# Weight loads of an encoder block: SyncE's queue for all, or every second place on GpSimd's queue

## Chip, cores and metric

The kernel runs on the eight cores of one Trainium2 chip. Each core computes 32 of the 256 tokens and reads every weight from its own memory; the cores exchange nothing. The metric is device time in microseconds (us) of the slowest core. In the profile PE is TensorE, PEld its weight load, DVE VectorE, ACT ScalarE, POOL GpSimd, SP SyncE.

## What is computed

One layer of an encoder block in float32, 256 tokens of width 2048, followed by a final RMSNorm. Cut to what matters:

```python
ada = silu(c) @ w_ada + b_ada            # six vectors: shift1, scale1, gate1, shift2, scale2, gate2
h   = rmsnorm(x) * (1 + scale1) + shift1
q, k, v, hq, ff, fb, i, g, ga, gb = split(h @ w_in)
A = differential_attention(rope(q), rope(k), v)        # 8 heads, over all 256 tokens
B = hgrn2(hq, ff, fb, i, g)                            # forward and backward scans, summed
x = x + gate1 * ((sigmoid(ga) * (A @ w_a) + sigmoid(gb) * (B @ w_b)) @ w_out)
h2 = rmsnorm(x) * (1 + scale2) + shift2
qp = h2 @ w_query
e, g = top_16_experts(qp, keys1, keys2)                # per token and head, of 16384 experts
x = x + gate2 * sum_k gelu(h2 . u[e_k]) * g_k * v[e_k]
out = rmsnorm(x)
```

Some 245 MB of weights and 67 MB of expert rows (u and v) go through each core once. For 32 tokens a weight is used once and not kept, so the kernel is a stream of weights with arithmetic beside it.

## The kernel before

**The ring.** Weights come into `ring`, ten chunks of 1 MiB, loaded two at a time. A pair of chunks is a *place* of 2 MiB (128 partitions of 16 KiB), so the ring holds five places. `stream` lists the 117 places in the order in which they are used, and notes for each chunk who uses it: TensorE (`pe_used`) or VectorE (`ada_used`).

**The order of the places.**

- 0 to 15: `w_ada` for scale1 and shift1, used by TensorE (L764).
- 16 to 75: eight units of `w_units`, four places each, used by TensorE (L702 for all tokens, L716 for the core's own). Behind nearly every one of them stands a place of `w_ada` (from 69 on `w_half`), which VectorE multiplies into `acc` (L1116); the units with an even number have no such place behind their fourth. Units 2 and 3, for example, are places 31, 33, 35, 37 and 38, 40, 42, 44, with `w_ada` in 32, 34, 36, 39, 41, 43 and 45.
- 76 to 83: units 8 and 9 without `w_ada` places; 84 to 91 `w_gb`; 92 to 99 the two branch weights; 100 to 107 `w_out`; 108 to 115 `w_query`; 116 the first part of `w_gate`.

**Who asks for them.** `load_place(eng, n)` has an engine wait until place n-5, which used the same room, is used up, and then issues one DMA (L364). SyncE does this for places 0 to 113 in one loop (`by_sync` is 114), GpSimd for 114 to 116. Between them SyncE also asks for `facts` and `lrow` (behind place 0), `x` (`hT`, behind place 3), and `keys` and `quarter` (behind place 102, once `ob_ready` is set). An engine's program runs in order: while it waits for one place, the next cannot be asked for.

**What GpSimd does besides.** At the start it makes constants (`ones`, `consts`), the last four of which wait for `facts`. Then it waits for `lb_ready` and makes `oml` (L421), waits for `ob_ready` and makes `sel` and `csb2` (L399, L425), asks for places 114 to 116, and then, as soon as the first expert numbers `eidx` are there, for 32 gathers of 2 MiB (L444). These use the ring's rooms and one more buffer (`rows`). VectorE forms the dots with `u` in place (L1441), TensorE sums `v` (L1067).

**Arrival.** Each room of the ring has a semaphore (`landed0` to `landed4`) that counts rounds; the places that GpSimd asks for have their own (`late0` to `late2`).

Of the kernel before, what the change touches and what calls it, by code (L numbers as in the profile page):

```python
# [51 lines left out]
RING = 10  # L52
PER = 2
# [36 lines left out]
def layer(nc, a, out):  # L90
# [18 lines left out]
    with ctx:  # L109
# [209 lines left out]
        for b in range(EARLY):  # L319
            gate_at += stream("pe_used", a["w_gate"][b])  # L320
        by_sync = own_at[WQ + 3][0] // PER

        def landed(eng, c):
            if c // PER >= by_sync:
                eng.wait_ge(S(f"late{c // PER - by_sync}"), 16)
            else:
                eng.wait_ge(S(f"landed{c % RING // PER}"), 16 * (c // RING + 1))

# [28 lines left out]
        def load_place(eng, n):  # L357

            c = PER * n
            for m in range(PER):  # L360
                if c >= RING:
                    used_up(eng, c + m - RING)
            done = f"late{n - by_sync}" if n >= by_sync else f"landed{c % RING // PER}"
            eng.dma_start(ring[:, c % RING:c % RING + PER, :, :], loads[n]).then_inc(S(done), 16)  # L364

        @block.sync
        def _(sp):
            for n in range(by_sync):
                c = PER * n
                load_place(sp, n)  # L370
                if n == 0:
                    sp.dma_start(facts[:, :], a["facts"]).then_inc(S("ld_small"), 16)
                    sp.dma_start(lrow[:, :], a["lrow"]).then_inc(S("ld_row"), 16)
                if n == 3:
                    sp.dma_start(hT[:, :, :], a["xT"]).then_inc(S("ld_x"), 16)
                if c == own_at[WO + 1][0]:

                    sp.wait_ge(S("ob_ready"), 1)
                    for t, n in ((keys, "keys"), (quarter, "quarter")):
                        sp.dma_start(t[:], a[n]).then_inc(S("ld_peer"), 16)  # L380
# [4 lines left out]
        @block.gpsimd  # L385
        def _(pool):
            pool.memset(ones[:, :], 1.0).then_inc(S("ones_set"), 1)
            pool.memset(eps[:, :], EPS).then_inc(S("ones_set"), 1)
# [29 lines left out]
            assert made[0] == CONSTS_MADE  # L418

            pool.wait_ge(S("lb_ready"), 4)  # L420
            pool.tensor_scalar(oml[:, :, :], lb[:, :, :], -1.0, 1.0, ALU.mult, ALU.add).then_inc(S("oml_ready"), 1)  # L421
            pool.wait_ge(S("ob_ready"), 1)
            where(sel[:, :], ones[0:NG, :], [[1, P]], 0, -OWN, ALU.is_ge)
# [12 lines left out]

            for n in range(by_sync, len(loads)):
                load_place(pool, n)
# [1116 lines left out]
```

## Time and profile before

| What | Value |
|---|---|
| Time, median of three runs | 962.19 us (960.72 to 963.27) |
| Time of the profiled execution | 962.11 us |
| Its span, first to last instruction, slowest core (core 3) | 960.4 us |
| Spans of the eight cores | 954.4 to 960.4 us |
| Moved by DMA on that core | 322.78 MB |
| Busy share of the span: PE, DVE, ACT, POOL | 68%, 30%, 11%, 6% |

The profiled execution was 0.08 us below the median, and 1.7 us of it lie outside the span. The profile draws the span in 40 slices of 24 us: a digit is the busy share of a slice in tenths, the DMA row is the mean of the core's 16 DMA engines, and the row below it says what they moved. DMA queues have numbers: q1 holds what SyncE asked for (the page calls it hardware_dynamic), q0 what GpSimd asked for (software_dynamic). An issue is short, since the engine only hands the transfer over; the row "DMA to landing" of a line says how long it then took until all of it had landed.

### The profile page before, as it was taken

The page shows a single profiled execution, that of the slowest core. Times are in us where ns is not written, and L with a number is a line of the kernel's source. Part 1 is how long each engine was busy: PE and PEld are TensorE (multiplying, and loading weights), DVE is VectorE, ACT ScalarE, POOL GpSimd, SP SyncE. Part 2 cuts the span into 40 slices and gives each one's busy share as a digit, 9 for nine tenths or more (in the row PEclk, how much of TensorE's full clock was granted, in tenths as well). Part 3 has the DMA queues.
Part 4 walks back from the last instruction along what each step waited for, and adds up shares of the span by engine and source line. Part 5 has one row for each costly group of instructions (what it writes and reads, how often), then busy time and mean ns, then how long its engine had stood idle before and what let it go on. Part 6 is the DMA issues. An engine that isn't in the chain of part 4 may idle for free.

```text
span 960.4 us, 7600 instructions; the slowest of 8 cores (954.4 to 960.4 us)
## 1 busy us (share of the span) xinstructions
PE 648.7 (68%) x3220; PEld 259.0 (27%) x3220; DVE 284.3 (30%) x391; ACT 108.3 (11%) x194; POOL 61.8 (6%) x63
## 2 busy tenths in 40 slices
PE   3464587889999889788788898774676334322326
PEld 0030132334443334233333364231233100000004
DVE  1002042335244316342440110000013373443342
ACT  0110020001010001001022232100122010000001
POOL 2000000000000000000000000000001222222210
PEclk8587689978788779999999978867568655556557
DMA  9999999999999999999999999999999999999994
GB/s 277 328 333 340 345 343 341 340 343 336 345 341 341 344 343 336 345 344 341 343 347 343 345 334 345 345 341 347 341 344 346 337 349 340 347 348 345 341 342 170
DMA packets 22940, 322.78 MB, mean 336 GB/s; under 512 B 2549, under 2 KB 2678, under 8 KB 2810
## 3 DMA queue, kind: packets, MB, share of 16 engines
q1 hardware_dynamic: 17002, 242.61, 74.1%
q0 software_dynamic: 5904, 79.69, 23.9%
q8 instruction: 25, 0.41, 0.2%
q14 instruction: 9, 0.07, 0.0%
HBM read 322.03 MB, written 0.26 MB: 336 GB/s over the span
## 4 chain that ended last, share of the span: by engine, by line
DMA 67%; PE 27%; DVE 4%; issue 1%; ACT 0%; SPq 0%; DVEq 0%
DMA ring<-w_units_dram 19%; DMA ring<-uv_dram,eidx 16%; DMA ring<-w_ada_dram 15%; PE ps L702 12%; DMA ring<-w_out_dram 6%; PE ps L716 5%; DMA ring<-w_gb_dram 4%; DMA ring<-w_query_dram 3%; DMA ring<-w_brb_dram 2%; PE ps L1067 2%; DVE acc L1116 2%; DVE ring L1441 1%; PE ps L732 1%; PE ps L764 1%; DMA facts<-facts_dram 1%
## 5 line engine op out<-in xcount | busy, mean ns | idle before, releaser
L702 PE MATMUL ps<-ring,hT 128*128 128x512 f32 x576 | 298.9, 678 | 54.1 <-DMA ring<-w_units_dram 53.4
L702 PEld LDWEIGHTS ps<-ring,hT 128*128 128x128 f32 x576 | 120.1, 214 | 234.6 <-issue 157.0
L1116 DVE SCALAR_TENSOR_TENSOR acc<-ring,cs,acc 128x2048 f32<-128x2048 f32 x45 | 105.8, 2351 | 122.6 <-DMA ring<-w_ada_dram 119.6
L1067 PE MATMUL ps<-ring,fa 128*32 128x512 f32 x208 | 47.1, 1043 | 87.1 <-DVE fa L1432 87.1
L1441 DVE CUSTOM_DVE_ANT_0 ring<-ring,h2rep 128x2048 f32<-128x2048 f32 x26 | 59.5, 2292 | 86.7 <-DMA ring<-uv_dram,eidx 86.7
L764 PE MATMUL ps<-ring,csb 128*32 128x512 f32 x256 | 48.3, 896 | 49.8 <-DMA ring<-w_ada_dram 48.9
L716 PE MATMUL ps<-ring,hT 128*32 128x512 f32 x448 | 64.7, 672 | 7.3 <-DMA ring<-w_gb_dram 7.3
L444 POOL DMA_INDIRECT ring<-uv_dram,eidx x26 | 43.0, 1653 | 98.3 <-PE ps L1067 77.6
L732 PEld LDWEIGHTS ps<-consts,ps_sb 128*128 128x128 f32 x224 | 35.3, 237 | 26.8 <-issue 26.7
L1067 PEld LDWEIGHTS ps<-ring,fa 128*32 128x32 f32 x208 | 8.4, 163 | 123.3 <-DVE fa L1432 102.4
L1067 PE MATMUL ps<-rows,fa 128*32 128x512 f32 x48 | 11.6, 1060 | 43.9 <-DVE fa L1432 40.3
L716 PE MATMUL ps<-ring,yT 128*32 128x512 f32 x128 | 25.7, 947 | 21.9 <-DMA ring<-w_out_dram 21.9
L732 PE MATMUL ps<-consts,ps_sb 128*128 128x32 f32 x224 | 37.1, 316 | 3.4 <-DVE ada L1128 1.5
L764 PEld LDWEIGHTS ps<-ring,csb 128*32 128x32 f32 x256 | 8.7, 141 | 86.1 <-DMA ring<-w_ada_dram 61.2
L490 ACT ACTIVATE ps_sb<-ps 128x512 f32<-128x512 f32 x28 | 16.7, 597 | 133.7 <-PE ps L716 133.4
L716 PE MATMUL ps<-ring,h2T 128*32 128x512 f32 x128 | 21.2, 809 | 12.3 <-DMA ring<-w_query_dram 10.1
L421 POOL TENSOR_SCALAR oml<-lb 128x2048 f32<-128x2048 f32 x1 | 1.9, 1897 | 419.3 <-ACT lb L571 419.3
L677 ACT ACTIVATE gel<-dots 128x2 f32<-128x2 f32 x16 | 3.3, 204 | 182.2 <-DVE dots L1441 182.2
L716 PEld LDWEIGHTS ps<-ring,hT 128*32 128x32 f32 x448 | 11.0, 115 | 39.5 <-issue 29.9
L1441 DVE CUSTOM_DVE_ANT_0 rows<-rows,h2rep 128x2048 f32<-128x2048 f32 x6 | 13.8, 2292 | 20.3 <-DMA rows<-uv_dram,eidx 20.3
L1353 DVE TENSOR_TENSOR x1T<-ps,ada 128x128 f32<-128x128 f32 x4 | 1.2, 292 | 52.1 <-PE ps L732 52.1
L716 PE MATMUL ps<-ring,obT 128*32 128x512 f32 x64 | 12.8, 938 | 5.2 <-DMA ring<-w_brb_dram 3.5
(275 smaller groups left out, 392.4 us busy)
## 6 DMA issues: line engine op xcount, KB each, us to landing
ring<-w_ada_dram SPq DMA_DIRECT2D x40, 2048.0 KB, 23.1
ring<-w_units_dram SPq DMA_DIRECT2D x40, 2048.0 KB, 23.0
ring<-w_gb_dram SPq DMA_DIRECT2D x8, 2048.0 KB, 22.5
ring<-w_out_dram SPq DMA_DIRECT2D x8, 2048.0 KB, 29.8
ring<-w_query_dram SPq DMA_DIRECT2D x6, 2048.0 KB, 27.7
ring<-w_half_dram SPq DMA_DIRECT2D x4, 2048.0 KB, 23.4
ring<-w_bra_dram SPq DMA_DIRECT2D x4, 2048.0 KB, 25.6
ring<-w_brb_dram SPq DMA_DIRECT2D x4, 2048.0 KB, 26.6
```

What stands on the lines that cost most here:

```text
L421: pool.tensor_scalar(oml[:, :, :], lb[:, :, :], -1.0, 1.0, ALU.mult, ALU.add).then_inc(S("oml_ready"), 1)
L444: pool.indirect_dma_start(out=slots[slot_of[pair % N_SLOTS]], out_offset=None, in_=a["uv"], in_offset=bass.IndirectOffsetOnAxis(ap=eidx[:, ...
L490: act.activation(dst, ps[2 + i % 2][:, :], ACT.Copy).then_inc(S("own_read"), 1)
L677: act.activation(gel[:, GROUP * g:GROUP * g + GROUP], dots[:, GROUP * g:GROUP * g + GROUP], ACT.Gelu)\
L702: mm = pe.matmul(ps[t][:, :], hT[:, 4 * j + k, P * t:P * t + P], ring[:, c % RING, k, :], start=(j == 0 and k == 0), stop=(j == 3 and k == 3))
L716: mm = pe.matmul(ps[2 + i % 2][OWN * k:OWN * k + OWN, :], lhs[:, 4 * j + k, 0:OWN], ring[:, c % RING, k, :], start=(j == 0), stop=(j == la ...
L732: mm = pe.matmul(folded[:, OWN * n:OWN * n + OWN], src[:, P * n:P * n + P], fold, start=True, stop=True)
L764: mm = pe.matmul(ps[4 + s][OWN * g:OWN * g + OWN, :], csb[:, k, :], ring[:, c % RING, g, :], start=(k == 0), stop=(k == KT - 1), tile_posi ...
L1067: mm = pe.matmul(ps[2][OWN * g:OWN * g + OWN, :], fa[:, (pair // GROUP) % 2, pair % GROUP, :], rows_of(pair, 1)[:, W * g:W * g + W], start ...
L1116: ins = dve.scalar_tensor_tensor(d, w, cs[:, k:k + 1], d, ALU.mult, ALU.add)
L1353: dve.tensor_tensor(x1T[:, at, :], folded3, ada[:, GATE1, at].unsqueeze(2).broadcast_to([P, 4, OWN]), ALU.mult)\
L1441: dve.tensor_tensor_reduce(rows, rows, h2rep[:, :], 1.0, 0.0, ALU.mult, ALU.add, dots[:, pair_n:pair_n + 1])\
```

## The change

SyncE asks for the places with an even number (0, 2, ... 116), GpSimd for those with an odd number (1, 3, ... 115). `x` goes behind place 2 on SyncE's queue. GpSimd's loads are put between its other work at four points: places 1 and 3 ahead of everything, 5 to 75 ahead of `oml`, 77 to 101 ahead of `sel`, 103 to 115 ahead of the gathers. Arrival now has ten semaphores, one for each room and asking engine. The bytes, the rooms, the uses and the waits for room are as they were.

```diff
-        by_sync = own_at[WQ + 3][0] // PER
+        def arrival(n):
+            return f"landed{n % (RING // PER)}_{'by_sync' if n % 2 == 0 else 'by_pool'}"
...
         @block.sync
         def _(sp):
-            for n in range(by_sync):
+            for n in range(0, len(loads), 2):
                 c = PER * n
                 load_place(sp, n)
...
-                if n == 3:
+                if n == 2:
                     sp.dma_start(hT[:, :, :], a["xT"]).then_inc(S("ld_x"), 16)
...
         @block.gpsimd
         def _(pool):
+            for n in (1, 3):
+                load_place(pool, n)
             pool.memset(ones[:, :], 1.0).then_inc(S("ones_set"), 1)
...
+            unit_8, out_1 = (c // PER + (c // PER + 1) % 2 for c in (all_at[8][0], own_at[WO + 1][0]))
+            for n in range(5, unit_8, 2):
+                load_place(pool, n)
             pool.wait_ge(S("lb_ready"), 4)
             pool.tensor_scalar(oml[:, :, :], lb[:, :, :], -1.0, 1.0, ALU.mult, ALU.add).then_inc(S("oml_ready"), 1)
+            for n in range(unit_8, out_1, 2):
+                load_place(pool, n)
             pool.wait_ge(S("ob_ready"), 1)
...
-            for n in range(by_sync, len(loads)):
+            for n in range(out_1, len(loads), 2):
                 load_place(pool, n)
```

What follows is the order of instructions on an engine, with what each waits for. On SyncE around units 2 and 3, before (these are places 40 to 45, one row each):

```order
L364 DMA ring<-w_units_dram 128x4096 [waits pe_used]
L364 DMA ring<-w_ada_dram 128x4096 [waits ada_used]
L364 DMA ring<-w_units_dram 128x4096 [waits pe_used]
L364 DMA ring<-w_ada_dram 128x4096 [waits pe_used]
L364 DMA ring<-w_units_dram 128x4096 [waits ada_used]
L364 DMA ring<-w_ada_dram 128x4096 [waits pe_used]
```

These rows alternate between waits for TensorE and for VectorE, and each stands behind all above it.

On SyncE at the same point now (the last two rows are places 38 to 42 and 44 to 52):

```order
L363 DMA ring<-w_units_dram 128x4096 [waits ada_used]
L363 DMA ring<-w_ada_dram 128x4096 [waits ada_used] x2
L363 DMA ring<-w_ada_dram 128x4096 [waits pe_used] x5
L363 DMA ring<-w_units_dram 128x4096 [waits pe_used] x3
L363 DMA ring<-w_units_dram 128x4096 [waits ada_used] x5
```

Places 39, 41 and 43 have left this queue.

On GpSimd at the same point now (the last two rows are places 39 and 41, and 43 to 51):

```order
L363 DMA ring<-w_ada_dram 128x4096 [waits pe_used] x8
L363 DMA ring<-w_units_dram 128x4096 [waits pe_used] x3
L363 DMA ring<-w_units_dram 128x4096 [waits ada_used] x5
L363 DMA ring<-w_ada_dram 128x4096 [waits ada_used] x2
L363 DMA ring<-w_ada_dram 128x4096 [waits pe_used] x5
```

Place 44, which waits for VectorE alone, stood behind place 43, which waits for TensorE; they are now on different engines.

On GpSimd between the constants and the first gather, before:

```order
L417 TENSOR_SCALAR consts<-consts,facts 128x128 [waits consts_made]
L421 TENSOR_SCALAR oml<-lb 128x2048 [waits lb_ready,consts_made]
L399 AFFINE_SELECT sel<-ones 4x128 [waits ob_ready]
L399 AFFINE_SELECT sel<-sel 4x128 [waits consts_made]
L425 COPY csb_90<-cs 128x512 [waits consts_made]
L364 DMA ring<-w_query_dram 128x4096 [waits pe_used] x2
L364 DMA ring<-w_gate_dram 128x4096 [waits pe_used]
L444 DMA rows_122<-uv_dram,eidx 128x4096 [waits eidx_ready]
```

Its small work stands ahead of all its loads here.

On GpSimd now, from the last places ahead of `oml` to the last ahead of the first gather:

```order
L363 DMA ring<-w_half_dram 128x4096 [waits pe_used] x2
L425 TENSOR_SCALAR oml<-lb 128x2048 [waits lb_ready]
L363 DMA ring<-w_units_dram 128x4096 [waits pe_used] x4
L363 DMA ring<-w_gb_dram 128x4096 [waits pe_used] x4
L363 DMA ring<-w_bra_dram 128x4096 [waits pe_used] x2
L363 DMA ring<-w_brb_dram 128x4096 [waits pe_used] x2
L363 DMA ring<-w_out_dram 128x4096 [waits pe_used]
L400 AFFINE_SELECT sel<-ones 4x128 [waits ob_ready]
L400 AFFINE_SELECT sel<-sel 4x128 [waits consts_made]
L431 COPY csb_90<-cs 128x512 [waits consts_made]
L363 DMA ring<-w_out_dram 128x4096 [waits pe_used] x3
L363 DMA ring<-w_query_dram 128x4096 [waits pe_used] x4
```

`oml` has moved behind the request for place 75, `sel` behind that for place 101, and place 116 (`w_gate`) has left GpSimd for SyncE.

## Rows read from the trace of the kernel before

**Rows 1.** The page: span, DMA busy share and GB/s in 40 slices.

```profile
span 960.4 us, 7600 instructions; the slowest of 8 cores (954.4 to 960.4 us)
...
DMA  9999999999999999999999999999999999999994
GB/s 277 328 333 340 345 343 341 340 343 336 345 341 341 344 343 336 345 344 341 343 347 343 345 334 345 345 341 347 341 344 346 337 349 340 347 348 345 341 342 170
```

**Rows 2.** The page: DMA queues, packets, MB, share of 16 engines' span.

```profile
q1 hardware_dynamic: 17002, 242.61, 74.1%
q0 software_dynamic: 5904, 79.69, 23.9%
```

**Rows 3.** The page: chain that ended last, by engine.

```profile
DMA 67%; PE 27%; DVE 4%; issue 1%; ACT 0%; SPq 0%; DVEq 0%
```

**Rows 4.** Core 3 by stretch: busy PE, PEld, DVE, ACT, POOL, PEclk, DMA share, GB/s.

```profile
0.00:24.00 24.00, 7.33 (x34) 1.59 (x34) 3.30 (x17) 1.50 (x2) 4.95 (x18) 0.89 0.91 277
...
264.00:288.00 24.00, 24.00 (x93) 9.89 (x93) 11.13 (x10) 4.68 (x11) 0.00 (x0) 0.81 0.98 339
...
720.00:744.00 24.00, 16.80 (x127) 8.60 (x126) 8.16 (x37) 6.08 (x12) 4.79 (x5) 0.81 0.98 340
```

**Rows 5.** Core 3, same columns: q1 alone, both queues, q0 alone.

```profile
100.00:700.00 600.00, 492.44 (x1882) 204.66 (x1886) 171.68 (x163) 78.26 (x138) 3.07 (x4) 0.84 1.00 342
706.00:730.00 24.00, 16.70 (x128) 10.41 (x120) 7.76 (x35) 5.03 (x10) 3.18 (x5) 0.79 0.99 340
744.00:904.00 160.00, 51.67 (x373) 12.18 (x376) 72.70 (x115) 8.05 (x21) 40.46 (x25) 0.57 0.99 345
```

**Rows 6.** GpSimd's load of place 114: issue in ns, and landing.

```profile
L364 POOL DMA_DIRECT2D ring<-w_query_dram x1: 761/761/761, 706.6 to 706.6; - x1
...
DMA to landing us min/median/max: 17.1/17.1/17.1
```

**Rows 7.** Landing of SyncE's two loads issued from 690 to 704.

```profile
DMA to landing us min/median/max: 30.2/31.0/31.9
```

**Rows 8.** Timeline of the gathers: start, us, engine, line, what, [idle before].

```profile
783.84 2.29 DVE L1441 CUSTOM_DVE_ANT_0 rows<-rows,h2rep 128x2048 f32<-128x2048 f32 x1 [1.52 <-DMA rows<-uv_dram,eidx]
784.61 2.33 POOL L444 DMA_INDIRECT ring<-uv_dram,eidx  x1 [10.88 <-PE ps L1067]
...
787.21 0.93 POOL L444 DMA_INDIRECT ring<-uv_dram,eidx  x1 [0.27 <-issue]
```

**Rows 9.** Chain in order of time, the start: start us, us, what.

```profile
1.25 10.39 DMA facts<-facts_dram
...
16.16 33.90 DMA ring<-w_ada_dram
```

**Rows 10.** Timeline of GpSimd from 430 to 735.

```profile
433.96 1.90 POOL L421 TENSOR_SCALAR oml<-lb 128x2048 f32<-128x2048 f32 x1 [419.35 <-ACT lb L571]
...
714.38 0.53 POOL L364 DMA_DIRECT2D ring<-w_gate_dram  x1 [5.58 <-PE ps L716]
728.38 1.02 POOL L444 DMA_INDIRECT rows<-uv_dram,eidx  x1 [13.47 <-DVE eidx L1413]
```

**Rows 11.** Timeline of VectorE: the first use of oml.

```profile
489.78 1.22 DVE L1290 TENSOR_TENSOR gx<-gx,oml 128x1024 f32<-128x1024 f32 x1
```

**Rows 12.** Timeline of SyncE: the issue of place 75.

```profile
462.79 0.33 SPq L364 DMA_DIRECT2D ring<-w_half_dram  x1
```

**Rows 13.** SyncE's issues of places 43 and 44.

```profile
274.10 0.33 SPq L364 DMA_DIRECT2D ring<-w_ada_dram  x1
274.52 0.38 SPq L364 DMA_DIRECT2D ring<-w_units_dram  x1
```

**Rows 14.** Landing of place 43, issued at 274.10.

```profile
DMA to landing us min/median/max: 12.7/12.7/12.7
```

**Rows 15.** VectorE's use of place 39, which place 44 waits for.

```profile
262.80 4.81 DVE L1116 SCALAR_TENSOR_TENSOR acc<-ring,cs,acc 128x2048 f32<-128x2048 f32 x2 [13.05 <-DMA ring<-w_ada_dram]
```

**Rows 16.** Landing of place 116, issued at 714.38.

```profile
DMA to landing us min/median/max: 26.3/26.3/26.3
```

More of the change, by code:

```diff
@@ L320, in layer @@
             gate_at += stream("pe_used", a["w_gate"][b])
-        by_sync = own_at[WQ + 3][0] // PER
+        def arrival(n):
+            return f"landed{n % (RING // PER)}_{'by_sync' if n % 2 == 0 else 'by_pool'}"
         def landed(eng, c):
[L324 to L327, printed above, removed]
+            eng.wait_ge(S(arrival(c // PER)), 16 * (c // (2 * RING) + 1))
         def used_up(eng, c):
@@ L362, in load_place @@
                     used_up(eng, c + m - RING)
-            done = f"late{n - by_sync}" if n >= by_sync else f"landed{c % RING // PER}"
-            eng.dma_start(ring[:, c % RING:c % RING + PER, :, :], loads[n]).then_inc(S(done), 16)
+            eng.dma_start(ring[:, c % RING:c % RING + PER, :, :], loads[n]).then_inc(S(arrival(n)), 16)
         @block.sync
         def _(sp):
-            for n in range(by_sync):
+            for n in range(0, len(loads), 2):
                 c = PER * n
@@ L373, in _ @@
                     sp.dma_start(lrow[:, :], a["lrow"]).then_inc(S("ld_row"), 16)
-                if n == 3:
+                if n == 2:
                     sp.dma_start(hT[:, :, :], a["xT"]).then_inc(S("ld_x"), 16)
-                if c == own_at[WO + 1][0]:
+                if c in (own_at[WO + 1][0], own_at[WO + 1][0] + PER):
                     sp.wait_ge(S("ob_ready"), 1)
```

## Prediction

> **What bounds the kernel now.** I read the page's head first, then the queues, the chain, and stretches of time. Over the span of 960.4 us the DMA row shows nine tenths or more in every slice but the last, and from the fourth slice to the last but one the rate stays between 334 and 349 GB/s, whatever the engines do [rows 1]. The two queues together hold the 16 DMA engines for 98.0% of the span, 74.1% from SyncE and 23.9% from GpSimd [rows 2]. So an engine is idle for some 19 us on average, and most of that has a place: 2.2 us in the first stretch of 24 us (share 0.91, [rows 4]) and about 12 us in the last slice (170 GB/s where 342 is usual, [rows 1]). Some 5 us are left for all the rest. The chain of waits says the same: 67% DMA, 27% PE [rows 3]. The kernel ends when its bytes are through. A change of who asks for them can move the time in three ways only: the rate, idle time of the DMA engines, or the two ends.
>
> One place is 2 MiB, 2.097 MB; at 342 GB/s [rows 5] it takes 6.1 us of all 16 engines.
>
> **The change, part by part.** The sums stand against the profiled execution: 960.4 us of span and 1.7 us around it, 962.1 us, 0.1 us below the median of the runs.
>
> *The rate.* GpSimd asks for 58 places where it asked for 3, SyncE for 59 where it asked for 114. The trace has stretches with either queue alone and one with both: 342 GB/s with q1 alone, 345 with q0 alone, 340 where both had work [rows 5]. Taken at their word, 58 places (121.6 MB) at 345 and not 342 would save 355.6 - 352.5 = 3.1 us; all 117 places (245.4 MB) at 340 would cost 721.8 - 717.5 = 4.3 us. The stretch with both is 24 us long, and slices of that length scatter from 334 to 349 [rows 1], so it is no evidence of a loss; nor are 3 GB/s between weights and gathers evidence that the queue made them. I take 0 and keep -3.1 and +4.3 as ends.
>
> *GpSimd's work.* The longer of its requests for `w_query` took 0.76 us [rows 6]; 55 more are at most 42 us on an engine that is busy 6% of the span. A request is late by that much at most if GpSimd is free. It need not be free: of two gathers asked for in a row, one took 2.33 us and ended 0.8 us after a 2.29 us operation of VectorE that had begun before it, the next took 0.93 us [rows 8]. So GpSimd may have to let VectorE finish, and a request of a place may be 2.33 - 0.93 = 1.4 us late, and behind a pair such as the 4.81 us of [rows 15] up to 4.8 us. None of it is on the path as long as an engine has other places queued: a place landed 12.7 us after its request even where the queue was short [rows 14], against 6.1 us for its own bytes. Price 0; without that cover 1.4 us for each late request.
>
> The Trainium skill (SBUF — State Buffer, "SBUF: two separate sides") speaks against this change: requests from GpSimd have their descriptors written by its own cores, which VectorE's two-port operations shut out, and it gives about 620 ns alone and 3100 ns beside a copy. By its figures 58 requests would be 58 x 2.48 = 144 us late in all if nothing covered them. The gathers of [rows 8] agree in kind (0.93 and 2.33 us); that the loads of weights are held up beside `acc` no row shows.
>
> *Work that GpSimd must pass.* `oml` ran at 433.96, when `lb` was there [rows 10]; it now stands behind place 75, requested at 462.79 [rows 12], so it ends by about 462.8 + 0.8 + 1.9 = 465.5. VectorE first reads it at 489.78 [rows 11]: 24 us of cover, price 0. `sel` and `csb2` move behind place 101 and are read in the last stage, well behind it; `lb_ready` and `ob_ready`, behind which places 77 and 103 now stand, are set before those places have room. All 0.
>
> *The start.* `facts` landed at 11.64 behind place 0 [rows 9]. With place 1 on the other queue the engines divide themselves between the two, so `facts` may come up to one place, 6.1 us, later, and with it TensorE's first matmul, GpSimd's last constants and the request for place 5. That request was made at 16.16 and landed 33.9 us later [rows 9]: 27.8 us of queue remain ahead of it. Price 0; 6.1 us if that queue were gone. `x` now shares a queue with four places and not with five, and TensorE needs it only behind six places of weights.
>
> *The order of landing.* This is the part with a sign on both sides. One queue serves place after place. Two are served side by side: place 114, asked for by GpSimd at 706.6, landed after 17.1 us, while the two that SyncE had asked for before it took 30.2 and 31.9 us [rows 6, 7]. So a place may land up to one place's time, 6.1 us, later than in one queue, because its successor is being loaded at the same time. Where TensorE waits for DMA anyway, that is absorbed. From 264 to 288 TensorE was busy for the whole 24 us and the DMA share fell to 0.98 [rows 4]: there the uses set when rooms come free, and the queue was at its shortest, 12.7 us [rows 14]. Against it stands the wait in order: place 44 was asked for at 274.52, straight after place 43 at 274.10 [rows 13], though the room that it needs was free when VectorE was done with place 39 at 262.80 + 4.81 = 267.6 [rows 15]. On two engines it can go 6.9 us earlier. I take +6.1 and -6.9 as cancelling: the trough stays at about 12 us and the 0.5 us of idle there (0.02 of 24 us) stays too. Ends: 0.5 us gained, 6.1 us lost.
>
> *The hand-over to the gathers.* Place 116 landed at 714.38 + 26.3 = 740.7 [rows 16], and the first gather was asked for at 728.38 [rows 10], 12.3 us before the queue would have run dry. If place 111, on which the expert numbers wait, came 6.1 us later, 6.2 us would remain. Price 0, with the 0.5 us of idle in this stretch [rows 4] possibly a little more.
>
> Sum: 962.1 + 0 = **962.1 us**, no change.
>
> **The rivals.**
>
> *A, faster: two queues feed the engines better.* The 3.1 us of the rate above, and the second and third slice (328 and 333 GB/s, [rows 1]) brought to 342, which is 24 x (14 + 9) / 342 = 1.6 us: 962.1 - 4.7 = **957.4 us**. For it speaks that q0 alone was the faster; against it that both together were not [rows 5], and that there is little idle time to fill. The Trainium skill (DMA: Bandwidth & Descriptors, "Rules for kernel authors") says that spreading DMAs over issuing engines brings no bandwidth, since they run on the same 16 engines; the 340 GB/s of the shared stretch agree. Chance 0.15.
>
> *B, slower: the queue runs dry where TensorE sets the pace.* The mechanism is the later landing without its counterweight, at the trough near 274 us: unit places come 6.1 us later, TensorE starts its full stretch 6.1 us later, the rooms come free later, and a queue of 12.7 us is down to 6.6 us, one place, while faster DMA engines have nothing left. It decides from a trough of about 10 us on (an estimate between 12.7 us, where 2% idle already show [rows 4, 14], and the 6.1 us of one place). Price up to 6.1 us: **968.2 us**; with one request of GpSimd held by VectorE at that point 969.6 us. Chance 0.20.
>
> *C, slower by much: GpSimd's requests are on the path throughout.* If each of 58 were late by the 1.4 us of [rows 8] and no queue covered it, 962.1 + 81 = **1043 us**. Against it stands the cover: queues of 12.7 to 34 us [rows 9, 14]. Chance 0.03. The rule behind it is that of the Trainium skill (SBUF — State Buffer, "SBUF: two separate sides") weighed above.
>
> **How the numbers follow.** 0.62 is left for the forecast. A is faster by 0.49%, B and C are slower by 0.63% and more; the bound is 0.3%, 2.9 us, about what a measurement of this kernel can tell from no change. So faster 0.15, same 0.62, slower 0.23. The forecast's own scatter and A reach down to 957, B with one held request up to 970; left out are C and the outer parts of the rate's and A's ends, less than 2 in 10.
>
> **What would show it.** Right: q0 and q1 hold near half the weights each, their shares still add up to 98%, the rate per slice stays at 334 to 349 GB/s, and places land 12 to 34 us after their request. The order of landing: the share between 264 and 288 stays at 0.98 and place 44 is asked for before place 43. Wrong for A: slices two and three above 340, or weights above 345 GB/s throughout. Wrong for B: slices near 270 or 370 us with 320 GB/s or less. Wrong for the start: place 5 requested late enough to leave a hole before 60 us. C would show GpSimd's requests of 2 us and more with VectorE's `acc` beside them, and an idle queue behind. A time below 957 or above 970 would mean that the rate of the memory depends on how the places are interleaved, which no row of one queue can tell.

## The result, and the profile after

The change made the kernel slower: 968.99 us (median of ten runs, 965.32 to 974.61) against 961.31 us (ten runs of the kernel before beside them, 959.85 to 965.31). The ratio is **1.008, 95% interval 1.0056 to 1.0104**. The time lies inside the predicted range, close to rival B's 968.2 us, and not at the forecast of no change.

The profiled execution took 965.07 us, 3.9 us less than the median of its kernel. It shows where the time goes, but less than half of how much; the last pair of experiments has a heavier execution.

The page of the changed kernel, slowest core:

```profile
span 962.9 us, 7599 instructions; the slowest of 8 cores (955.1 to 962.9 us)
...
DMA  9999999999999997999999999999999999999995
GB/s 291 344 344 342 346 344 344 345 347 339 345 341 340 341 333 259 322 347 344 336 348 342 344 341 348 335 342 350 346 343 346 342 339 342 345 347 349 344 340 181
...
q0 software_dynamic: 13824, 195.04, 58.0%
q1 hardware_dynamic: 9082, 127.26, 39.5%
...
DMA 63%; PE 28%; DVE 5%; issue 2%; another core or an unknown queue 2%; ACT 0%; SPq 0%; POOLq 0%; DVEq 0%; ACTq 0%
```

Against [rows 1 to 3]: the bytes are split as planned, the two queues still hold the DMA engines for 97.5% of the span, and DMA still leads the chain. The rate is the same almost everywhere. What is new is a hole in slices 16 and 17 (360 to 408 us): 259 and 322 GB/s, where the row of before has 334 to 349. The same in stretches of core 4, which is the slowest here (columns: stretch, its length, busy us of PE, PEld, DVE, ACT, POOL, granted clock, DMA share, GB/s):

```profile
0.00:24.00 24.00, 2.94 (x14) 1.01 (x18) 2.73 (x14) 1.50 (x2) 6.17 (x20) 1.00 0.93 290
264.00:288.00 24.00, 17.90 (x84) 7.31 (x83) 9.13 (x9) 3.49 (x10) 1.05 (x2) 0.93 1.00 341
355.00:400.00 45.00, 44.22 (x160) 18.39 (x152) 17.40 (x11) 7.35 (x15) 2.12 (x4) 0.81 0.88 288
720.00:744.00 24.00, 15.61 (x141) 8.06 (x141) 8.20 (x37) 6.59 (x13) 4.80 (x5) 0.86 0.98 342
```

The stretches of [rows 4] are not where time was lost: 0.93 at the start, 1.00 near 274 us, 0.98 at the hand-over to the gathers. From 355 to 400 us the share is 0.88, some 5.4 us of idle DMA engines. In the same stretch of the kernel before, core 4 had a share of 1.00 and 340 GB/s:

```profile
355.00:400.00 45.00, 42.90 (x151) 17.96 (x150) 19.93 (x13) 5.93 (x12) 0.00 (x0) 0.79 1.00 340
```

How the hole arises is told by the chain of waits, followed on core 4 (start, us, what). Before:

```profile
314.44 25.62 DMA ring<-w_units_dram
...
340.10 8.69 PE ps L702 x16
...
362.03 8.62 PE ps L702 x16
```

And now:

```profile
316.44 28.43 DMA ring<-w_units_dram
...
344.92 9.78 PE ps L708 x16
...
367.95 8.62 PE ps L708 x16
...
384.84 28.43 DMA ring<-w_units_dram
```

Both chains pass through place 52, the last of unit 4, which TensorE needs. Before, it was asked for at 314.44 and landed 25.6 us later. Now it was asked for at 316.44 and needed 28.4 us. TensorE starts on it at 344.92 and not at 340.10, and all behind it is 5 to 6 us later: place 53, the first of unit 5, at 355.97 and not 350.05, place 55 at 367.95 and not 362.03.

Of the 4.8 us, 2.0 had been lost before the request. Where the other 2.8 went is told by the landings of the 16 engines' shares, which the trace has for every place. Before, the shares of place 52 came in from 335.03 to 340.06, behind all of place 51 (333.52) and ahead of all of place 53 (341.58 to 346.14). Now they come from 329.87 to 344.88, and those of place 53, asked for 14.8 us later on GpSimd's queue, from 339.07 to 349.83. Place 52 shared the engines first with place 51 and then with place 53. Some engines had loaded their part of 53 before another was done with 52, and a place counts only when the last of its 16 parts is there: fifteen parts of 52 had come by 338.84, the last came 6.0 us behind them.

Place 52 is an extreme case. Over all eight cores a place's parts are spread no wider than before (median 6.3 us before; now 4.0 on GpSimd's queue, 5.8 on SyncE's), and places hardly ever overtake each other (once in 472 landings, places 17 to 75). What changed throughout is the rhythm. From the landing of one place to that of the next it was 5.5 to 6.7 us before (10th to 90th percentile of those 472), and it is 2.8 to 9.7 us now. A place that lands late in this rhythm is what a user waits for.

What that does to VectorE:

```profile
336.54 1.29 DVE L1119 TENSOR_SCALAR acc<-ring,cs 128x2048 f32<-128x2048 f32 x1 [1.76 <-DMA ring<-w_ada_dram]
...
368.20 0.17 DVE L1274 RECIPROCAL sm<-sm 128x2 f32<-128x2 f32 x1 [27.92 <-ACT sm L566]
...
368.93 4.79 DVE L1122 SCALAR_TENSOR_TENSOR acc<-ring,cs,acc 128x2048 f32<-128x2048 f32 x2
```

At 336.54 it begins with place 51. Then it waits 27.92 us for the attention's `sm`, whose matmuls TensorE does behind place 53. Place 54 had landed at 357.55, but VectorE uses it up only from 368.93 on (before: from 363.01), and only then do its room and the next come free. By then the queue is nearly empty: the places asked for at 368.03 and 374.28 land after 10.6 and 12.8 us, where the same two places (58 and 59) took 15.5 and 15.6 us before.

The landing times by queue (from request until all has landed, median us) say the same for the whole run of core 4; before, all were on SyncE's queue, on this core at 23.5 (`w_ada`) and 22.1 (`w_units`):

```profile
ring<-w_ada_dram SPq DMA_DIRECT2D x22, 2048.0 KB, 23.9
ring<-w_units_dram SPq DMA_DIRECT2D x20, 2048.0 KB, 26.5
ring<-w_units_dram POOLq DMA_DIRECT2D x20, 2048.0 KB, 21.4
ring<-w_ada_dram POOLq DMA_DIRECT2D x18, 2048.0 KB, 19.7
```

SyncE's unit places now take 26.5 us, GpSimd's `w_ada` places 19.7. Core 4 shows this strongly: over all eight cores the medians are 24.2 (before 22.9) and 22.7 (before 23.5).

### The profile page after: what moved, and what is told of

It reads as the page before. It is cut to its first block, busy times and chain, and to the rows that moved or that the text cites. A ratio compares the mean times of both kernels' runs of the same rounds, so it can differ in the third digit from the quotient of the medians.

```text
span 962.9 us, 7599 instructions; the slowest of 8 cores (955.1 to 962.9 us)
## 1 busy us (share of the span) xinstructions
PE 632.6 (66%) x3220; PEld 253.5 (26%) x3220; DVE 284.1 (30%) x391; ACT 108.1 (11%) x194; POOL 86.5 (9%) x118
## 4 chain that ended last, share of the span: by engine, by line
DMA 63%; PE 28%; DVE 5%; issue 2%; another core or an unknown queue 2%; ACT 0%; SPq 0%; POOLq 0%; DVEq 0%; ACTq 0%
DMA ring<-w_units_dram 16%; DMA ring<-uv_dram,eidx 15%; PE ps L708 13%; DMA ring<-w_ada_dram 12%; PE ps L722 5%; DMA ring<-w_gb_dram 4%; DMA ring<-w_out_dram 3%; DMA ring<-w_gate_dram 3%; DMA ring<-w_query_dram 3%; DMA ring<-w_brb_dram 3%; DMA ring<-w_half_dram 2%; PE ps L1073 2%; PE ps L770 2%; DVE acc L1122 2%
## 5 line engine op out<-in xcount | busy, mean ns | idle before, releaser
L722 PE MATMUL ps<-ring,hT 128*32 128x512 f32 x448 | 66.9, 693 | 10.7 <-DMA ring<-w_gb_dram 10.7
L770 PE MATMUL ps<-ring,csb 128*32 128x512 f32 x256 | 42.7, 824 | 43.8 <-DMA ring<-w_ada_dram 43.8
L450 POOL DMA_INDIRECT ring<-uv_dram,eidx x26 | 38.3, 1472 | 101.6 <-PE ps L1073 78.9
L738 PEld LDWEIGHTS ps<-consts,ps_sb 128*128 128x128 f32 x224 | 32.1, 218 | 28.1 <-issue 28.0
L738 PE MATMUL ps<-consts,ps_sb 128*128 128x32 f32 x224 | 34.0, 299 | 7.5 <-DVE ada L1134 5.6
L722 PE MATMUL ps<-ring,yT 128*32 128x512 f32 x128 | 23.2, 883 | 21.3 <-DMA ring<-w_out_dram 21.3
L363 POOL DMA_DIRECT2D ring<-w_units_dram x20 | 10.6, 532 | 224.2 <-PE ps L722 112.9
L363 POOL DMA_DIRECT2D ring<-w_ada_dram x18 | 9.8, 543 | 196.5 <-PE ps L770 86.5
## 6 DMA issues: line engine op xcount, KB each, us to landing
ring<-w_units_dram SPq DMA_DIRECT2D x20, 2048.0 KB, 26.5
ring<-w_ada_dram POOLq DMA_DIRECT2D x18, 2048.0 KB, 19.7
ring<-w_half_dram POOLq DMA_DIRECT2D x4, 2048.0 KB, 21.9
```

The lines of the kernel that those rows point to most:

```text
L450: pool.indirect_dma_start(out=slots[slot_of[pair % N_SLOTS]], out_offset=None, in_=a["uv"], in_offset=bass.IndirectOffsetOnAxis(ap=eidx[:, ...
L722: mm = pe.matmul(ps[2 + i % 2][OWN * k:OWN * k + OWN, :], lhs[:, 4 * j + k, 0:OWN], ring[:, c % RING, k, :], start=(j == 0), stop=(j == la ...
L738: mm = pe.matmul(folded[:, OWN * n:OWN * n + OWN], src[:, P * n:P * n + P], fold, start=True, stop=True)
L770: mm = pe.matmul(ps[4 + s][OWN * g:OWN * g + OWN, :], csb[:, k, :], ring[:, c % RING, g, :], start=(k == 0), stop=(k == KT - 1), tile_posi ...
```

## The experiments

Ratios are to the kernel before, run beside each on the same chip; its median was 961.28 us for the first four, 976.96 for the next four, 964.60 for `x9` to `x11`, 976.32 for `x12` and `x13`, and 963.78 for the last two. So ratios are compared, not times. The theory after the result was: the two queues are served side by side, a place lands later than in one queue, and the ring loses lookahead (places that are asked for ahead of their use). Its rivals: GpSimd's queue is worse by itself; requests out of order do the harm; one hole behind the attention is all of it; two queues cost rate.

### Sharing in one part of the run

```diff
-            for n in range(0, len(loads), 2):
+            for n in [n for n in range(len(loads)) if n not in by_pool]:
...
 # x1_fifo_mid: the change, but places 38 to 67 all on SyncE
+by_pool = [n for n in range(len(loads)) if n % 2 and not 38 <= n < 68]
 # x2_shared_mid: the kernel before, with only odd places 39 to 67 (and 114 to 116) on GpSimd
+by_pool = [n for n in range(len(loads)) if n > 113 or n % 2 and 38 <= n < 68]
 # x11_shared_late: only odd places from 77 on (and 114 to 116)
+by_pool = [n for n in range(len(loads)) if n > 113 or n % 2 and n > 75]
```

> The changed kernel, but places 38 to 67 are all asked for by SyncE in order; GpSimd keeps the odd places ahead of and behind them (43 of 58). Order theory (two queues let VectorE's places overtake TensorE's, TensorE starts the attention stretch later, VectorE holds its rooms longer, the DMA engines run dry between 355 and 400 us): the hole of 0.2 to 5.4 us per core there goes, ratio to before 1.000 to 1.003. Queue theory (what GpSimd asks for costs by itself, by late requests or a lower rate): three quarters of the loss stay, ratio 1.006.

> The kernel before, but the odd places from 39 to 67 are asked for by GpSimd (and 114 to 116, as before). Order theory: the hole between 355 and 400 us is there, ratio 1.005 to 1.010. Queue theory: 15 places of 58, a quarter of the loss, ratio 1.002.

> The kernel before, with the odd places from 77 to 113 on GpSimd's queue as well as 114 to 116; everything before place 76 as in the kernel before. VectorE uses no place there, and TensorE uses them in order. Theory (landing out of turn costs where the users run close behind the queue, which is the stretch with VectorE's places): 0.999 to 1.002 of before. Rival (sharing costs by the number of places shared, 19 of 58 here): 1.002 to 1.004.

Measured: `x1` 1.003 (1.0007 to 1.0054), `x2` 1.0044 (1.0026 to 1.0062), `x11` 1.0013 (0.9998 to 1.0028). The two complements add up to 0.0074, near the 0.008 of the whole. By the medians, fifteen shared places in the middle cost more than the other 43 together, but the two intervals overlap. `x2` also stayed below the 1.005 that was expected of its theory. The hole between 355 and 400 us went with the sharing in `x1` (share 1.00 on all cores); in `x2` the share was 0.96 to 1.00 there.

The nineteen places from 77 on, which TensorE alone uses and in order, cost 0.0013, which is not told apart from nothing. Yet the profiled execution of `x11`, the slowest of its twelve (972.94 us), ran dry just there. Cores 0 and 4:

```profile
480.00:620.00 140.00, 127.08 (x627) 59.38 (x629) 24.47 (x34) 34.21 (x53) 5.82 (x11) 0.75 0.97 325
...
480.00:620.00 140.00, 114.56 (x642) 54.72 (x641) 24.75 (x35) 34.69 (x54) 7.69 (x15) 0.88 1.00 342
```

Seven cores had shares of 0.96 to 0.98, at granted clocks of 0.75 to 0.84; core 4, at 0.88, lost nothing. So the loss is made where VectorE's and TensorE's places alternate, by the medians above all in the middle of them, but not only there.

### All on GpSimd's queue

```diff
 # x3_all_pool: places 1 to 116 and x on GpSimd's queue
-            for n in range(0, len(loads), 2):
+            for n in [n for n in range(len(loads)) if n not in by_pool]:
...
+        by_pool = [n for n in range(len(loads)) if n > 0]
```

> All places but the first, and x, asked for by GpSimd in order, so one queue again, but GpSimd's. Order theory: one queue serves in order, no hole, ratio 0.999 to 1.003. Queue theory: twice as many places of GpSimd as in the change, twice the loss, ratio 1.016 or more. GpSimd's requests 0.5 to 2.4 us each, at most 3% of its time.

Measured: 1.0009 (0.9992 to 1.0026). One queue costs nothing that can be told from zero, whichever engine asks. (Its slowest core has two slices of 289 and 313 GB/s behind 590 us, so a single hole in one execution proves little by itself; the ratios carry the argument.) That ends the theory that GpSimd's queue is worse by itself. It also ends rival C, as the rows of the change do:

```profile
L363 POOL DMA_DIRECT2D ring<-w_units_dram x20: 527/530/584, 142.3 to 517.4; - x20
L363 POOL DMA_DIRECT2D ring<-w_ada_dram x18: 527/530/664, 1.3 to 319.2; - x18
```

(line, engine, operation, then min/median/max ns.) GpSimd's requests for these places took 530 ns in the median, the longest 664, in a stretch in which VectorE's `acc` operations run. The Trainium skill (SBUF — State Buffer, "SBUF: two separate sides") has GpSimd kept from writing descriptors while VectorE runs a two-port operation, and gives about 3100 ns for a DMA beside a copy. No request of these rows was held up like that.

### Requests in order

```diff
 # x5_in_order: the change; each request waits for the previous place's room too
                 if c >= RING:
                     used_up(eng, c + m - RING)
+                if c >= RING + PER:
+                    used_up(eng, c + m - RING - PER)
```

> The changed kernel, but each engine asks for a place only once the room of the place before it is free too, so requests leave in order as from one queue; service is still side by side. Side-by-side theory (two places are loaded at once, the one needed first lands later): the loss stays, ratio 1.006 to 1.011. Out-of-order theory (a place asked for ahead of its turn takes engines from the one in turn): the loss goes, ratio 1.000 to 1.003.

Measured: 1.0086 (1.0058 to 1.0114), the same as the change. Requests out of order are neither the harm nor a gain that these intervals show: the 6.9 us by which place 44 can be asked for earlier is worth nothing here. The places land more evenly than in the change (4.3 to 8.3 us apart, as above), and the loss is no smaller. The added wait may itself cost lookahead; but the rhythm alone does not give the size of the loss.

### One queue for each user

```diff
 # x8_by_user: VectorE's 28 places (and 114 to 116) on GpSimd, TensorE's on SyncE
+by_pool = [n for n in range(len(loads)) if chunks[PER * n][0] == 'ada_used' or n > 113]
```

> The kernel before, but GpSimd asks for the places that VectorE uses (28 of the 117, all between 17 and 75), SyncE for those of TensorE (and GpSimd for 114 to 116 as before). Each queue then waits for one kind of use mostly. Side-by-side theory: VectorE's places still take half the engines while one is asked for, ratio 1.003 to 1.007. Out-of-order theory: more of it, 1.006 and above. If what cost was places of both kinds waiting behind each other in a queue: 1.000 or below.

Measured: 1.0065 (1.004 to 1.009). Half as many places on GpSimd's queue, and by the medians most of the loss; half of it, 1.004, is the lower end of the interval. So that the loss does not go by the number of places is not shown by this run alone. It goes with `x2` and `x11` above, where 15 places cost 0.0044 and 19 cost 0.0013. It is enough for a loss that a place of VectorE's is loaded beside one of TensorE's.

### Closing the hole

```diff
 # x4_dve_first: the change; VectorE uses place 54 before it waits for the attention
-            ada_chunks(4)
+            ada_chunks(6)
...
             normed("oa_root", "in_order", "on_ready", 14, 22)
-            ada_chunks(4)
+            ada_chunks(2)
```

> The changed kernel, but VectorE uses one place of w_ada (54) ahead of its wait for the attention's root and not behind it. If rooms that VectorE holds while it waits make the hole: place 59 is asked for some 10 us earlier, the hole shrinks to below 1 us per core, ratio 1.000 to 1.004. If the loss is in the queue or the rate, it stays: ratio 1.007 to 1.009.

Measured: 968.85 us, 1.0081 (1.0056 to 1.0106). The hole is gone, the loss is not. Core 7 of this kernel, in stretches (columns as above):

```profile
355.00:400.00 45.00, 38.53 (x150) 16.48 (x148) 20.02 (x13) 5.93 (x12) 2.11 (x4) 0.89 0.99 333
400.00:700.00 300.00, 252.64 (x1102) 108.31 (x1106) 62.70 (x76) 47.76 (x75) 15.46 (x27) 0.77 0.99 335
```

From 355 to 400 us the share is 0.99 to 1.00 on all cores (0.88 to 0.99 in the change), but from 400 to 700 us it is 0.99 on five of them, where one per cent is 3 us (in the change on one). Of the two times expected, the one for a loss that does not come from this hole was met, and with that fell the idea that the hole behind the attention is all of the cause. It is one place of several where too little is queued.

### Less work for TensorE

```diff
 # x6_half_before / x7_half_after: half of L702's contraction left out, before and change
-                for k in range(4):
+                for k in range(2):
```

> The kernel before, with two of the four matmuls per chunk and token tile left out at L702 (half the contraction of the product for all tokens, so some 150 us less of TensorE). DMA-bound throughout: ratio 0.995 to 1.001, no idle of the DMA engines between 30 and 700 us.

> The changed kernel with the same half of L702 left out. If the loss needs TensorE at the pace of the DMA (holes where the uses are late): ratio to the kernel before within 0.002 of that of the kernel before with the half left out. If side-by-side service costs by itself (rate, queues): 0.006 to 0.010 above it.

Measured: `x6` 0.9993 (0.997 to 1.0016), `x7` 1.0046 (1.0017 to 1.0075). With TensorE busy for 551 us of the span and not some 655 (`x14`), the time of before does not move, as its DMA bound says. The loss by sharing shrinks only to 1.0046 - 0.9993 = 0.0053, between what the two theories had expected (0.002 or less; 0.006 to 0.010). So "the queue runs dry only where TensorE sets the pace" seems too narrow. The intervals are wide here, and how much of the loss went is not sharp. From 24 to 270 us, at shares of 1.00, `x7` moved 335.9 GB/s and `x6` 337.7, which is 246 x 1.8/337.7 = 1.3 us: that two queues cost a little rate is not ruled out.

### A room less

```diff
 # x9_four_rooms: the kernel before, SyncE alone, weights in four of the five rooms
+USED = 8
...
-                if c >= RING:
-                    used_up(eng, c + m - RING)
+                if c >= USED:
+                    used_up(eng, c + m - USED)
...
-            eng.dma_start(ring[:, c % RING:c % RING + PER, :, :], loads[n]).then_inc(S(done), 16)
+            eng.dma_start(ring[:, c % USED:c % USED + PER, :, :], loads[n]).then_inc(S(done), 16)
```

> The kernel before, SyncE alone, but the weights use only four of the ring's five rooms (chunk c goes to c % 8); the gathers keep all rooms, with the unused one first. Theory (sharing costs about one place of lookahead, and only that makes the loss): the same loss as the change, 1.005 to 1.012 of before, with idle DMA engines between 250 and 620 us and none elsewhere. Rival (five rooms are more than is needed, and the loss of the change is something in two queues themselves): 1.000 to 1.002. If it comes out above 1.02, a room is worth more than what sharing takes, and sharing takes only a part of one.

Measured: 1.0091 (1.0065 to 1.0116). This is about the loss of the change, made with one queue and four rooms. So a lack of lookahead is enough for such a loss. That sharing takes just one room's worth is argued from the like size, not shown. Its page, slowest core:

```profile
DMA  9999999899999998999999999999999999999995
GB/s 277 341 337 336 344 341 339 290 336 338 347 309 336 336 343 264 328 336 339 306 338 345 342 344 344 343 343 338 338 345 342 342 344 340 348 344 343 344 342 195
...
ring<-w_ada_dram SPq DMA_DIRECT2D x40, 2048.0 KB, 19.9
ring<-w_units_dram SPq DMA_DIRECT2D x40, 2048.0 KB, 15.5
```

Places land 19.9 and 15.5 us after their request, since less is queued, and there are holes in slices 8, 12, 16 and 20 (290, 309, 264 and 306 GB/s). Slice 16 is that of the change. Slice 8 (171 to 195 us) lies outside the stretch that was expected: a missing room is felt earlier than sharing is.

### Side by side, but in turn

```diff
 # x10_halves: each place divided by partitions, 0 to 63 by SyncE, 64 to 127 by GpSimd
+            lo = P // 2 if by == "by_pool" else 0
+            eng.dma_start(ring[lo:lo + P // 2, c % RING:c % RING + PER, :, :], loads[n][lo:lo + P // 2]).then_inc(S(arrival(n, by)), 16)
 # x12_chunks_two: each place (and x) divided by its two chunks, all 128 partitions
+            m = 1 if by == "by_pool" else 0
+            eng.dma_start(ring[:, c % RING + m:c % RING + m + 1, :, :], loads[n][:, m:m + 1]).then_inc(S(arrival(n, by)), 16)
 # x13_chunks_one: the kernel before, both chunks asked for one after the other by the same engine
+            for m in range(PER):
+                eng.dma_start(ring[:, c % RING + m:c % RING + m + 1, :, :], loads[n][:, m:m + 1]).then_inc(S(done), 16)
```

> Both queues as in the change, but each place is divided between them by partitions: SyncE asks for partitions 0 to 63 of every place, GpSimd for 64 to 127, each waiting for the whole room as before. Both queues are busy all the time and are served side by side, yet what is served side by side is the same place, so places land in turn. Theory (landing out of turn is what costs): 0.998 to 1.002 of before, DMA share 0.99 or more between 350 and 620 us. Rival (two queues of weights side by side cost by themselves, in the engines or in the memory): 1.006 to 1.010 like the change. Something else, twice as many requests of half the size, could add a little to either.

`x10` ran at 1.2914 (1.285 to 1.2979). Its page:

```profile
DMA  9999999999999999999999999999999999999996
GB/s 210 216 231 232 233 235 232 245 251 249 250 250 252 249 249 246 247 258 257 255 256 257 258 254 256 256 245 251 249 236 246 244 230 337 339 348 346 346 359 274
...
ring<-w_ada_dram SPq DMA_DIRECT2D x40, 1024.0 KB, 35.3
ring<-w_ada_dram POOLq DMA_DIRECT2D x40, 1024.0 KB, 21.9
```

The DMA engines are never idle, yet move some 250 GB/s until the gathers, of 128 partitions, bring 337 and more. The run says nothing on order: transfers of half the partitions are a slower load (`x12` below, also halves on two queues but of all 128 partitions, moves 334). The Trainium skill (DMA: Bandwidth & Descriptors, "Rules for kernel authors") advises against dividing a transfer into partition halves; here that cost 29%. The landing times are of use: halves asked for within 0.5 us of each other took 35.3 us in one queue and 21.9 in the other. SyncE's queue also had `x`, 2 MiB, ahead, and never caught up. That fits what the Trainium skill (DMA: Bandwidth & Descriptors, "Queues, rings and completion order") says, that an engine takes turns between its queues. If so, a longer queue gets no larger share.

> Both queues, each place divided between them by its two chunks of 1 MiB (all 128 partitions): SyncE asks for the first chunk of every place, GpSimd for the second, both after the whole room is free; x is divided the same way, so that neither queue falls behind. Two queues are served side by side all the time, but with two halves of one place, so places land in turn. Theory (landing out of turn, that is lookahead, is what costs): within 0.2% of x13_chunks_one, and the DMA share between 350 and 620 us as in x13. Rival (service side by side costs by itself): 0.6% to 1.0% above x13, like the change above the kernel before. Requests of half the size may make both slower than before by the same amount; if x13 is far slower than before, the stream is no longer the same and the pair is weak evidence.

> The kernel before with each place asked for as two transfers of 1 MiB, one for each chunk, back to back on the same engine (SyncE for places 0 to 113, GpSimd for 114 to 116), after the whole room is free. Both theories: the same time as before, 0.998 to 1.004, unless transfers of 1 MiB with rows of 8 KiB run slower. It is the control of x12_chunks_two.

Measured: `x12` 1.007 (1.0045 to 1.0094), `x13` 1.0025 (1.0012 to 1.0038). Requests of 1 MiB cost 0.0025 in one queue already. Two queues add 0.0045: less than the 0.008 of the change, more than the 0.002 that was expected of landing in turn. Core 4 of `x12`, then of `x13`:

```profile
core 4: us, PE busy (x) PEld busy (x) DVE busy (x) ACT busy (x) POOL busy (x), PEclk, DMA share, GB/s
24.00:270.00 246.00, 172.98 (x617) 65.91 (x614) 66.86 (x74) 23.91 (x41) 19.49 (x37) 0.82 1.00 334
```

```profile
core 4: us, PE busy (x) PEld busy (x) DVE busy (x) ACT busy (x) POOL busy (x), PEclk, DMA share, GB/s
24.00:270.00 246.00, 187.40 (x611) 68.93 (x612) 67.25 (x74) 24.11 (x41) 0.00 (x0) 0.75 1.00 335
```

The share is 1.00 throughout, and the rate is 1 to 2 GB/s lower with two queues (means over the cores 333.9 and 335.9). So for requests of this size, part of the loss is rate and not idle time. The halves did not quite land in turn either: from place 8 to 107 GpSimd's came 4.0 us behind SyncE's in the median. The pair does not settle the last point, and it was the reason for one more.

### Idle time or rate: both kernels once more, on one chip

```diff
 # x14_before_again: the kernel before; x15_after_again: the change (its one diff is above)
-            for n in range(by_sync):
+            for n in range(0, len(loads), 2):
```

> The kernel before, unchanged, for its profile on the same chip as x15_after_again: ratio 0.998 to 1.002; DMA share 1.00 from 24 to 355 us and 0.99 or more from 355 to 620 us on all cores.

> The change, unchanged, on the same chip as x14_before_again: ratio 1.005 to 1.011. Theory (order of landing alone): from 24 to 270 us, where the DMA engines are never idle, the same rate as x14 within 1 GB/s on the mean of the eight cores, and from 270 to 620 us a mean idle time per core of 3 to 6 us more than in x14, which makes up the loss. Rival (side-by-side service costs rate as well): 1.5 to 2.5 GB/s less than x14 from 24 to 270 us, and half of the loss or more there and in the same rate later on, at full DMA share.

Measured: 1.0011 (0.9999 to 1.0023) and 1.0072 (1.0044 to 1.0101). The profiled executions took 961.81 and 975.87 us, so this pair shows more than the median loss. The kernel before, core 4, and the change, cores 0 and 2:

```profile
core 4: us, PE busy (x) PEld busy (x) DVE busy (x) ACT busy (x) POOL busy (x), PEclk, DMA share, GB/s
24.00:270.00 246.00, 191.14 (x635) 71.05 (x636) 67.75 (x75) 25.67 (x43) 0.00 (x0) 0.76 1.00 342
355.00:620.00 265.00, 242.33 (x1003) 107.73 (x1005) 74.34 (x68) 45.83 (x76) 3.07 (x4) 0.81 1.00 343
```

```profile
core 0: us, PE busy (x) PEld busy (x) DVE busy (x) ACT busy (x) POOL busy (x), PEclk, DMA share, GB/s
24.00:270.00 246.00, 170.96 (x660) 66.10 (x652) 68.45 (x80) 24.92 (x43) 10.17 (x19) 0.86 1.00 342
355.00:620.00 265.00, 240.38 (x911) 103.73 (x908) 72.75 (x63) 44.08 (x73) 13.27 (x22) 0.79 0.96 324
...
core 2: us, PE busy (x) PEld busy (x) DVE busy (x) ACT busy (x) POOL busy (x), PEclk, DMA share, GB/s
24.00:270.00 246.00, 172.57 (x660) 66.06 (x653) 67.97 (x77) 25.48 (x43) 10.70 (x20) 0.86 1.00 343
355.00:620.00 265.00, 222.47 (x1001) 99.65 (x1003) 76.28 (x68) 45.72 (x76) 14.97 (x26) 0.91 1.00 342
```

Before, TensorE was busy for 242 of 265 us on core 4, at a granted clock of 0.81, and the DMA engines were never idle. In the change core 0 has the same load (240 us, clock 0.79), and the share falls to 0.96. Core 2, at a clock of 0.91 with TensorE busy for 222 us, loses nothing. The same holds for the rest: cores 0, 1, 6 and 7, at clocks of 0.79 to 0.84, have shares of 0.96 to 0.98 there, cores 2 to 5, at 0.90 and 0.91, 0.98 to 1.00. So the change takes reserve away, and the cores lose that happen to need it: spans go from 957.6 to 973.8 us here, and from 956.4 to 960.1 in `x14`.

The sum, in means over the eight cores: until 270 us 342.0 GB/s before and 340.9 now, both at share 1.00. Then, before and now, 343.9 and 339.0 (270 to 355 us), 342.0 and 336.1 (355 to 480), 342.8 and 333.8 (480 to 620), at shares of 1.00 before and 0.996, 0.986 and 0.981 now. Idle time is 85 x 0.004 + 125 x 0.014 + 140 x 0.019 = 4.7 us per core. The bytes not moved come to 246 x 1.1/342 + 85 x 4.9/343.9 + 125 x 5.9/342 + 140 x 9/342.8 = 7.8 us, of the 8.2 us by which the mean span grew (958.0 to 966.2). So about 4.7 us is idle time, and about 3.1 us is a lower rate of busy engines (the shares are read to 0.01, so some tenths can be either). That idle time alone makes up the loss, as the theory had it, is not so. Two queues need not be the reason for the lower rate: in `x9`, with one queue, the same sum against `x14` (another chip, with the same median of before to 0.1%) gives 9.2 us, of which some 6 are idle and 3 a lower rate (337.0, 331.4, 336.4 and 341.6 GB/s at shares of 0.992, 0.976, 0.986 and 0.998 in the four stretches). And in the first pair of profiles the rate up to 270 us was 342.0 before and 342.9 after. Most of the lower rate goes with running dry: of the 3.1 us, 0.8 fell before 270 us, where nothing ran dry, and from 355 to 620 us core 0 moved 324 GB/s at a share of 0.96, some 337 while busy, where core 2 moved 342. Why, no run here shows.

## Why the prediction was wrong

- *The bound.* Right: DMA, before and after; half as much work in L702 does not move the time (`x6`).
- *The rate.* Taken as 0, held within 1.1 GB/s either way where nothing runs dry, in the two pairs of profiles of both kernels (1.8 lower in `x7` against `x6`). A did not come: the second and third slice have 344 and 344 GB/s on core 4, which had 344 and 342 there before; what [rows 1] has is core 3's. On core 3 they went from 328 and 333 to 337 and 341, but the kernel before has 335 and 347 there in `x14`, so that is scatter.
- *GpSimd's work.* Right at 0, and too careful: 0.53 us for a request and not 0.76, and no request for a place held by VectorE.
- *Work that GpSimd must pass.* Right: on core 4 `oml` was done at 471.7, 6 us later than estimated, and first read at 496.6.
- *The start.* Price right, size wrong. On core 4 `facts` landed at 20.62 and place 5 was asked for at 26.44, 9 to 10 us later than [rows 9] have it on core 3 and not 6.1. The queue covered it, no hole before 60 us.
- *The order of landing.* **This is the step that failed**: "I take +6.1 and -6.9 as cancelling". On core 4 place 44 was indeed asked for 6.7 us earlier (265.36, not 272.05) and still landed 3.0 us later (294.12, not 291.08). The gain is worth nothing (`x5`), the loss stays: 7.7 us by the medians, where the prediction had 0, and 6.1 us, one place, as its unfavourable end. It is like the loss of a room, 0.0091 (`x9`) against 0.008. The term also left out that engines which run dry now and then move less while busy.
- *The hand-over to the gathers.* Right: 0.98 from 720 to 744 us, as before.
- *Rival B* had the mechanism, a later landing that leaves too little queued, and, at 6.1 us, nearly the price. That its 968.2 lies so near is in part luck: it priced one late landing at one trough, and the loss is idle time and rate at several, which the slowest core has most of. Its place was wrong: the share near 274 us stayed at 1.00. The queue ran dry near 370 us, which it named as a sign, and in other executions at other places up to 620 us. Its condition, TensorE at the pace, was probably too narrow (`x7`).

The deeper fault is that the trough was read at one point of one core. On the same core 3, place 58, asked for at 366 us, landed after 14.2 us, hardly more than the 12.7 us at 274. In `x14` a ring of five places covered every core, at clocks of 0.81 to 0.92 from 355 to 620 us; with sharing it covers some (`x15`, cores 2 and 0). One queue can run out too: in `x3` core 0, at 0.74, had a share of 0.97 from 480 to 620 us. The slowest core of eight decides the time: in the six executions of `x15` against 17 of the kernel before on its chip, the mean span of a core grew by 3.7 us (959.2 to 962.9), that of the slowest by 7.3 (962.1 to 969.4).

What stays open is the 0.0045 of `x12` over `x13`. Whether it is the 4.0 us between the halves, or a rate that two queues of 1 MiB requests cost, was not told apart. Nor is it shown how uneven landing adds up to the size of the loss. No version tried beats the kernel before; nearest is one queue, on either engine.

## What to carry to other kernels

The DMA engines were busy all the time here, so a second queue had no bandwidth to win, and it changed when things land: a later place is loaded beside the one that is waited for, and that one can be complete later. In this kernel that cost about as much as one buffer of a ring of five. To price it before moving any request, run the old kernel with one buffer less. Waiting in order in a queue that stays nearly full cost nothing here (`x5`), so there was nothing to gain by removing it.

## What was not expected of the hardware

Transfers of 2 MiB divided into partitions 0 to 63 and 64 to 127 on two queues moved some 250 GB/s with all DMA engines busy, against 342 for whole ones. Two queues that were given equal work and one extra load of 2 MiB stayed apart: in `x10` 35.3 against 21.9 us from request to landing. Places on two queues still land in order, but 2.8 to 9.7 us apart where one queue has 5.5 to 6.7. And engines that run dry now and then also move less while busy, with one queue (`x9`) as with two (`x15`): some 3 us each.
